# Decoder step on one core: conditioning groups 5 to 8 move from the prompt heads into the index stage

## The chip, the cores and the metric

The kernel runs on one core of one Trainium2 chip. The metric is the device time of one execution in microseconds (us); lower is better. Engines are named as in the profile: PE multiplies matrices, PEld is its loading of weights, DVE is the vector engine, ACT the scalar engine, POOL and SP here only start transfers (SPq is SP's sequencer, which issues DMAs). An execution is two layers, one after the other, with the same program.

## The reference, cut to what matters

Two layers of a decoder run for a prompt (512 tokens) and for a sample group (8 sequences of 4 new tokens, each with 2048 cached tokens in 16 pages). All arrays are float32. Of one layer, for both groups:

```python
mod = (c @ w_ada_l + b_ada_l).reshape(c.shape[0], N_MOD, -1)      # N_MOD = 9 groups of 1024 columns
sh1, sc1, gt1, sh2, sc2, gt2, sh3, sc3, gt3 = [mod[:, m][:, None, :] for m in range(N_MOD)]
f = swiglu(rms_norm(x, g[0]) * (1 + sc1) + sh1, w_gu[0], w_dn[0])
x = x + 0.5 * gt1 * rms_norm(f, g[1])
h = rms_norm(x, g[2]) * (1 + sc2) + sh2
xl, gl, q, k, v, qi, ki, wi = project(h, w_in_l, pos)
xc, new_buf = causal_conv(xl, conv_buf, cw, cb)
hs, hT = rg_lru(xc, h0, wa, ba, wx, bx, lam)
y_lru = (hs * jax.nn.gelu(gl.astype(F32))).astype(h.dtype)
y_att = attn_fn(q, k, v, qi, ki, wi)     # index scores, top-k keys, attention over the chosen keys
y = jnp.concatenate([y_lru, y_att.astype(h.dtype)], axis=-1) @ w_o
x = x + gt2 * rms_norm(y, g[3])
f = swiglu(rms_norm(x, g[4]) * (1 + sc3) + sh3, w_gu[1], w_dn[1])
x = x + 0.5 * gt3 * rms_norm(f, g[5])
```

`c` has one row for the prompt and one for each of the 8 sequences. The groups 5 to 8 of `mod` (gt2, sh3, sc3, gt3) are first read after the product with `w_o`, so they can be computed anywhere before it. The attention chooses 128 keys of a prompt query and 256 of a sample query by the index scores.

## The kernel before

Every engine has a program of its own, written out by hand in the order in which it runs; semaphores join them, and nothing is reordered by a planner. In a layer the stages are: groups 0 and 1 of the conditioning, first FFN (with groups 2 to 4 between its halves), input projection, index stage, prompt heads, sample softmax and values, output projection, second FFN.

**Conditioning.** A group is 1024 columns of `w_ada`, eight pieces of 128 columns. SP loads a piece (512 KB) into one of four weight buffers `wslot`, as soon as that buffer's last reader is done (`ada_used` or `w_split`). Four pieces are a round, so a group is two rounds. PE multiplies a piece in `ada_chunk` (eight products, into a quarter of one PSUM bank), DVE copies the four results of a round to `modT` in `ada_half`, PE transposes and sums them in `ada_transposes` (eight products for a group), and DVE adds the bias in `ada_bias`. The next round overwrites the same bank, so it waits for `ada_half`.

**Index stage.** The sample's keys are read in four chunks of 4 pages for each sequence, each chunk in two halves of 4 sequences. A half is 16 transfers of 96 KB (`load_page`): 10 from SP, 6 from POOL, each with the page number loaded from a table first. There are two buffers `kpage`, one for each half, so the loads of a half wait for the products of the same half of the chunk before (`kp_used`). PE multiplies a half in `page_products` (index products at L731, scores at L735) and sums a chunk's index heads in `chunk_sums` (L746). ACT reads the two results out of PSUM in `chunk_read` (L1071, L1072). In the middle stand the prompt's 12 index products (`DOTS`, PE L775, ACT L1096, DVE L1530), which lead to the prompt's top-k: 16 rounds of `max` and `match_replace` on DVE for three tiles (`top_rounds`, L1545, L1548). Then DVE copies the sample's scores (L1555 to L1561), and the heads start.

**Prompt heads.** For 4 tiles of 128 queries and 8 heads each, PE runs `scores` (L801), `transposes` (L811), `group_count` (L819) and `values` (L828), and after the last a conditioning piece (`ada_chunk`, L624): 32 heads, 32 pieces, groups 5 to 8. `ada_transposes` (L633) stands at the first head of tiles 1 to 3 and once behind the last head. DVE masks (L1608, L1612) and at the same time finds the sample's 256th score bit by bit (L1586, L1588, L1570), one bit for each head.

**POOL** loads, behind its part of the keys, the sample's values: 128 transfers of 64 KB into `vpage`. The sample's value products (L921) need the pages of sequences 0 to 3 in their first half and 4 to 7 in their second.

Of the kernel before, what the change touches and what calls it, by code (L numbers as in the profile page):

```python
# [22 lines left out]
ACT = mybir.ActivationFunctionType  # L23
AX = mybir.AxisListType

P = 128
# [173 lines left out]
def decoder(nc, a):  # L200

    with ExitStack() as ctx:
# [269 lines left out]
        def key_loads(eng, on_sp, l, pair):  # L472


            who, first, after, full = ((passed[0], 0, KEYS_SP, kp_full) if on_sp
                                       else (passed[2], KEYS_SP, PAGES, kp_full_pool))
            if isinstance(pair, int):

                hold(eng, who, dn_read.sem, dn_read.at(l, DC))
            for i in range(2):  # L480
                hold(eng, who, kp_used[i].sem, kp_used[i].at(l, pair))
                for n in range(first, after):
                    q, k = divmod(n, 4)
                    load_page(eng, a["key_pages"], l, pair * 4 + ((i * Q4 + q) * PAGES + k), kpage[i][:, q, k:k + 1, :],
                              full[i])
# [3 lines left out]
        def _(sp):  # L489
# [6 lines left out]
            with sp.Fori(0, DEPTH) as l:  # L496
# [54 lines left out]
                with sp.Fori(1, CHUNKS) as pair:  # L551
                    key_loads(sp, True, l, pair)
# [6 lines left out]
                pieces(ADA2, ada, first=5 * DC, rounds=RPF)  # L559
                pieces(ADA2, ada, first=5 * DC, start=RPF, rounds=3 * RPF)  # L560
# [10 lines left out]
        def _(pe):  # L571
# [97 lines left out]
            with pe.Fori(0, DEPTH) as l:  # L669
# [53 lines left out]
                def page_products(c, i):  # L723
# [4 lines left out]
                    pe.wait_ge(id_read.sem, id_read.at(l, c * 2 + (i + 1 - 2)))  # L728
                    hold(pe, passed[1], ks_read.sem, ks_read.at(l, c * 2 + (i + 1 - 2)))
                    for q in range(Q4):  # L730
                        mm(ps[q * CW:(q + 1) * CW, 4 + i, 0:2 * P].rearrange("p (k n) -> p k n", k=4),  # L731
# [48 lines left out]
                for i in range(2):  # L780
# [60 lines left out]
                for n in range(TILES * HEADS):  # L841
# [7 lines left out]
                    if i and hd == 3:  # L849
                        pe.wait_ge(ada_read.sem, ada_read.at(l, 5 + i))  # L850
# [15 lines left out]
                hold(pe, passed[1], modT_ready.sem, modT_ready.at(l, 2 * NMOD))  # L866
                ada_transposes(l, NMOD - 1, 0)
# [6 lines left out]
                pe.wait_ge(ada_read.sem, ada_read.at(l, NMOD))  # L874
# [70 lines left out]
        def _(sc):  # L945
# [80 lines left out]
            with sc.Fori(0, DEPTH) as l:  # L1026
# [38 lines left out]
                def chunk_read(c, i):  # L1065
# [5 lines left out]
                    act_fn(relu[:, i, :], ps[:, 4 + i, 0:2 * P], ACT.Relu).then_inc(id_read.sem, 1)  # L1071
# [19 lines left out]
                chunk_read(2, 0)  # L1091
# [6 lines left out]
                for c, i in ((2, 1), (3, 0), (3, 1)):  # L1098
                    chunk_read(c, i)
# [98 lines left out]
        def _(dve):  # L1198
# [6 lines left out]
            with dve.Fori(0, DEPTH) as l:  # L1205
# [290 lines left out]

                dve.wait_ge(root_b.sem, root_b.at(l, 1))
# [21 lines left out]
                v.tensor_copy(bias_p[:, 0, 0:P], tri)  # L1519

# [18 lines left out]
                def top_rounds(rounds):  # L1539


                    for _ in range(rounds):
# [272 lines left out]
```

## Time and profile before

| what | us |
|---|---|
| median of 3 runs | 2950.74 |
| lowest, highest | 2950.48, 2950.94 |
| the profiled execution, its own time | 2960.4 |
| its span in the profile | 2958.8 |

The profile is of one execution, which took 9.7 us longer than the median of the timed runs. Its times count from the start of its span. The page gives busy time and idle time of each engine; idle time of an engine that nobody waits for costs nothing, and a busy engine sets the end only where the next engine waits for it. In layer 1 the index stage runs from about 676 to 789 us and the heads from 789.57 to 946.7 us; layer 2 does the same some 1467 us later.

### The profile page before, as it was taken

What the parts mean: (1) busy time and instruction counts of PE and PEld (TensorE: products, weight loads), DVE (VectorE), ACT (ScalarE), POOL (GpSimd) and SP (SyncE); (2) the same over time, 40 slices, a digit from 0 to 9 for tenths busy, and PEclk for the clock granted to TensorE, in tenths of its full rate; (3) what the DMA queues carried; (4) which work ended last, traced back from release to release, by engine and by line L of the source; (5) the groups of instructions that cost most, each with busy time, mean ns of one, the idle gap of its engine ahead of it and who ended that gap; (6) DMA issues with size and microseconds to landing.
All of it is one profiled execution on the core that took longest, in us unless ns stands there. A gap on an engine that the chain in (4) does not pass through costs nothing.

```text
span 2958.8 us, 55908 instructions
## 1 busy us (share of the span) xinstructions
PE 2569.1 (87%) x20562; PEld 2357.8 (80%) x20562; DVE 1168.7 (39%) x2098; ACT 781.7 (26%) x1106; POOL 192.9 (7%) x361
## 2 busy tenths in 40 slices
PE   4999899795499879999979997988855997899997
PEld 4999799782276869999969996988723767799997
DVE  3333221465844353332243331133667443533322
ACT  2333122323121333322223320222221222333221
POOL 0000000002332000000000000000023320000000
PEclk8999899896555989999969996998965558899998
DMA  6233533223553212222253226233145521222222
GB/s 207 85 90 87 173 102 92 79 53 102 148 155 107 58 57 85 85 76 83 85 148 87 85 88 194 82 87 80 39 124 151 152 85 57 72 85 86 75 84 69
DMA packets 516995, 291.39 MB, mean 98 GB/s; under 512 B 20546, under 2 KB 510179, under 8 KB 516483
## 3 DMA queue, kind: packets, MB, share of 16 engines
q1 hardware_dynamic: 503938, 263.40, 30.7%
q0 software_dynamic: 12928, 26.38, 3.2%
q8 instruction: 68, 1.11, 0.2%
q14 instruction: 61, 0.49, 0.1%
HBM read 285.95 MB, written 3.77 MB: 98 GB/s over the span
## 4 chain that ended last, share of the span: by engine, by line
PE 82%; DVE 6%; issue 5%; DMA 3%; SPq 2%; ACT 2%; DVEq 0%; ACTq 0%
PE ps L613 65%; PE ps L624 3%; PE ps L801 3%; PE ps L828 3%; DMA sb_wslot<-w_ada 2%; PE ps L633 2%; PE ps L811 2%; PE ps L596 1%; DVE sb_x L1274 1%; ACT sb_h L964 1%; SPq L461 1%; PE ps L775 1%; DVE sb_h L1268 1%; SPq L463 1%; DVE sb_arena L1548 1%
## 5 line engine op out<-in xcount | busy, mean ns | idle before, releaser
L974 ACT ACTIVATE sb_w_hi<-sb_wslot 128x1024 fp32r<-128x1024 f32 (+2 forms) x322 | 333.0, 1037 | 1449.4 <-PE ps L613 1312.4
L613 PE MATMUL ps<-sb_h_lo,sb_w_hi 128*128 128x272 f32 x3360 | 697.2, 289 | 0.0
L1225 DVE TENSOR_TENSOR sb_w_lo_ffn<-sb_wslot,sb_w_hi 128x1024 fp32r<-128x1024 f32 (+1 forms) x272 | 324.1, 1194 | 778.9 <-ACT sb_w_hi L974 778.4
L613 PE MATMUL ps<-sb_h_hi,sb_w_hi 128*128 128x272 f32 x2816 | 585.7, 289 | 31.2 <-DVE sb_h_lo L1252 31.2
L613 PE MATMUL ps<-sb_h_hi,sb_w_lo_ffn 128*128 128x272 f32 x2816 | 585.3, 289 | 0.0
L613 PEld LDWEIGHTS ps<-sb_h_lo,sb_w_hi 128*128 128x128 f32 x3360 | 531.9, 190 | 0.0
L613 PEld LDWEIGHTS ps<-sb_h_hi,sb_w_hi 128*128 128x128 f32 x2816 | 445.7, 189 | 32.3 <-issue 32.3
L613 PEld LDWEIGHTS ps<-sb_h_hi,sb_w_lo_ffn 128*128 128x128 f32 x2816 | 442.3, 190 | 0.0
L613 PE MATMUL ps<-sb_act_hi,sb_w_hi 128*128 128x272 f32 x1408 | 295.3, 291 | 11.1 <-DVE sb_w_lo_ffn L1225 11.1
L613 PE MATMUL ps<-sb_act_lo,sb_w_hi 128*128 128x272 f32 x1408 | 294.0, 290 | 0.0
L613 PE MATMUL ps<-sb_act_hi,sb_w_lo_ffn 128*128 128x272 f32 x1408 | 293.7, 290 | 0.0
L613 PEld LDWEIGHTS ps<-sb_act_hi,sb_w_hi 128*128 128x128 f32 x1408 | 223.2, 191 | 11.7 <-DVE sb_w_lo_ffn L1225 11.7
L613 PEld LDWEIGHTS ps<-sb_act_lo,sb_w_hi 128*128 128x128 f32 x1408 | 223.0, 191 | 0.0
L613 PEld LDWEIGHTS ps<-sb_act_hi,sb_w_lo_ffn 128*128 128x128 f32 x1408 | 222.6, 190 | 0.0
L624 PE MATMUL ps<-sb_wslot,sb_cT 128*32 128x128 f32 x2304 | 142.8, 405 | 69.0 <-DMA sb_wslot<-w_ada 65.2
L463 POOL DMA_DIRECT2D sb_down<-key_pages x96 | 53.4, 556 | 1973.1 <-issue 1973.1
L1292 DVE SCALAR_TENSOR_TENSOR sb_tsil<-sb_tsil,ps 128x544 f32<-128x544 f32 x88 | 63.4, 721 | 275.5 <-PE ps L613 275.5
L624 PEld LDWEIGHTS ps<-sb_wslot,sb_cT 128*32 128x32 f32 x2304 | 86.6, 156 | 100.3 <-DMA sb_wslot<-w_ada 83.1
L1225 DVE TENSOR_TENSOR sb_w_lo_mid<-sb_wslot,sb_w_hi 128x1024 fp32r<-128x1024 f32 (+1 forms) x50 | 59.9, 1204 | 178.5 <-ACT sb_w_hi L974 178.5
L613 PE MATMUL ps<-sb_h_hi_mid,sb_w_hi 128*128 128x272 f32 x544 | 116.8, 296 | 15.6 <-DVE sb_h_lo L1252 15.6
L613 PE MATMUL ps<-sb_h_hi_mid,sb_w_lo_mid 128*128 128x272 f32 x544 | 113.9, 291 | 0.0
L613 PEld LDWEIGHTS ps<-sb_h_hi_mid,sb_w_hi 128*128 128x128 f32 x544 | 87.4, 192 | 17.1 <-issue 16.2
(248 smaller groups left out, 2759.7 us busy)
## 6 DMA issues: line engine op xcount, KB each, us to landing
sb_wslot<-ffn_w_gu SPq DMA_DIRECT2D x176, 512.0 KB, 3.7
sb_wslot<-w_ada SPq DMA_DIRECT2D x144, 512.0 KB, 4.6
sb_wslot<-ffn_w_down SPq DMA_DIRECT2D x64, 512.0 KB, 3.5
sb_wslot<-w_in SPq DMA_DIRECT2D x32, 512.0 KB, 3.8
sb_down<-key_pages SPq DMA_DIRECT2D x160, 96.0 KB, 2.0
sb_wslot<-ffn_w_down SPq DMA_DIRECT2D x32, 384.0 KB, 3.1
sb_down<-key_pages POOLq DMA_DIRECT2D x96, 96.0 KB, 2.3
sb_wslot<-w_out SPq DMA_DIRECT2D x16, 512.0 KB, 4.0
```

The lines of the kernel that those rows point to most:

```text
L461: page = eng.value_load(pages[0:1, bass.ds(seq_page, 1)], min_val=0, max_val=POOL - 1)
L463: eng.dma_start(dst.rearrange("p a n -> p (a n)"), src).then_inc(full.sem, 16)
L596: last = mm(ps[0:m, 2 * pair + b, 0:TH], weights[kc], moving[kc][:, b * TH:(b + 1) * TH], start=(kc == 0), stop=(kc == n - 1))
L613: last = mm(ps[:, 2 * pair + b, 0:TH], weights, moving[:, kc, b * TH:(b + 1) * TH], start=first, stop=final)
L624: last = mm(ps[g * CW:(g + 1) * CW, bank, i * P:(i + 1) * P], cT[:, kc, :], wslot[i][:, kc, :], start=(kc < P // CW), stop=(kc >= DC - P / ...
L633: last = mm(ps[:, bank, m * NC_:(m + 1) * NC_], modT[:, m, :], parts_sum, start=True, stop=True)
L801: mm(ps[:, 4 + n % 2, 0:(i + 1) * P], proj[half * HD:(half + 1) * HD, QQ + hd // 2, i * P:(i + 1) * P], head_keys(half, hd // (HEADS // NK ...
L811: last = nc.tensor.transpose(ps[:, 6 + n % 2, j * P:(j + 1) * P], prob[n % 2][:, j * P:(j + 1) * P], ident)
L828: last = mm(ps[:, 2 + i % 2, hd * HD:(hd + 1) * HD], probT[n % 2][:, j * P:(j + 1) * P], vtok[:, j, kv * HD:(kv + 1) * HD], start=(j == 0) ...
L974: act_fn(w_hi[s][:, 0:rows, 0:cols], wslot[i][:, 0:rows, 0:cols], ACT.Copy).then_inc(w_hi_done.sem, 1)
L1225: v.tensor_tensor(w_lo[s][:, 0:rows, 0:cols], wslot[i][:, 0:rows, 0:cols], w_hi[s][:, 0:rows, 0:cols].bitcast(F32), ALU.subtract).then_inc ...
L1292: v.scalar_tensor_tensor(tok2(tsil[:, i, :]), tok2(tsil[:, i, :]), 0.5, halves(2 * i + 1), ALU.mult, ALU.mult).then_inc(act_raw.sem, 1)
```

## The change

The conditioning pieces of groups 5 to 8 leave the heads. They stand as eight rounds in the index stage: on SP, one round of four pieces behind each half of the key loads (and the first behind chunk 0, the last behind the last half); on PE, between the page products; on DVE, round 0 between two steps of the recurrence, round 1 before the index sums, rounds 2 to 7 ahead of every third top-k round, the biases ahead of every sixth. POOL's program is the same. The index products of both halves now share bank 4, since bank 5 belongs to the rounds. The first half of chunk 2 moves behind the 12 index products on PE and ACT. The loop over chunks on SP is written out.

```diff
@@ SP
                 key_loads(sp, True, l, 0)
-                with sp.Fori(1, CHUNKS) as pair:
-                    key_loads(sp, True, l, pair)
+                def ada_round(r):
+                    for n in range(RING):
+                        piece(ADA2, r, n, rows(ada[:, :, (5 * DC + r * RING + n) * P:(5 * DC + r * RING + n + 1) * P]))
+                ada_round(0)
...
-                pieces(ADA2, ada, first=5 * DC, rounds=RPF)
-                pieces(ADA2, ada, first=5 * DC, start=RPF, rounds=3 * RPF)
+                for c in range(1, CHUNKS):
+                    for i in range(2):
+                        chunk_loads(sp, True, l, c, i)
+                        ada_round(c * 2 + i - 1)
+                ada_round(2 * CHUNKS - 1)
@@ PE, page_products
-                    pe.wait_ge(id_read.sem, id_read.at(l, c * 2 + (i + 1 - 2)))
+                    pe.wait_ge(id_read.sem, id_read.at(l, c * 2 + i))
@@ PE, index stage
+                def ada_round(r):
+                    if r:
+                        pe.wait_ge(modT_ready.sem, modT_ready.at(l, 2 * 5 + r))
+                    for n in range(RING):
+                        ada_chunk(l, ADA2, r, n, 5)
+                ada_round(0)
                 pe.wait_ge(wh_ready.sem, wh_ready.at(l, 1))
                 chunk_sums(0)
-                for i in range(2):
-                    page_products(1, i)
+                page_products(1, 0)
+                ada_round(1)
+                page_products(1, 1)
                 chunk_sums(1)
-                page_products(2, 0)
...
+                ada_transposes(l, 5, 3)
+                ada_round(2)
+                page_products(2, 0)
+                ada_round(3)
                 page_products(2, 1)
                 chunk_sums(2)
-                for i in range(2):
-                    page_products(3, i)
+                pe.wait_ge(ada_read.sem, ada_read.at(l, 5 + 1))
+                ada_transposes(l, 6, 3)
+                ada_round(4)
+                page_products(3, 0)
+                ada_round(5)
+                page_products(3, 1)
                 chunk_sums(3)
+                pe.wait_ge(ada_read.sem, ada_read.at(l, 5 + 2))
...
                 last.then_inc(idx_pe.sem, 1)
+                ada_transposes(l, 7, 4)
+                ada_round(6)
+                ada_round(7)
+                pe.wait_ge(ada_read.sem, ada_read.at(l, 5 + 3))
+                ada_transposes(l, 8, 4)
                 hold(pe, passed[1], ks_read.sem, ks_read.at(l, NSEQ))
+                pe.wait_ge(ada_read.sem, ada_read.at(l, NMOD))
@@ PE, heads
-                    if hd == 0 and i:
-                        pe.wait_ge(yt_read.sem, yt_read.at(l, i - 1))
-                        ada_transposes(l, 5 + i - 1, 1)
-                    if hd == 4:
-                        pe.wait_ge(modT_ready.sem, modT_ready.at(l, 2 * (5 + i) + 1))
-                    ada_chunk(l, ADA2, i * RPF, hd, 0)
@@ DVE
+                def ada_mid(r):
+                    ada_half(5 + r // 2, r % 2, ADA2, r + 1, 5)
+                ada_mid(0)
...
                 v.tensor_copy(bias_p[:, 0, 0:P], tri)
+                ada_mid(1)
...
-                    for _ in range(rounds):
+                    for r in range(rounds):
+                        if r % 6 == 0:
+                            ada_bias(5 + r // 6, 3 if r < 12 else 4)
+                        if r % 3 == 0:
+                            ada_mid(2 + r // 3)
```

On SP, behind the ten key pages of a half (here the first half of chunk 1), the program before goes on with the next page of the second half:

```order
L463 DMA sb_down<-key_pages 128x192
L461 TENSOR_LOAD sb_pages [waits kp_used1]
L461 ISA x2
L463 ISA
L463 DMA sb_down<-key_pages 128x192
```

The changed program has four pieces of `w_ada` between the two halves:

```order
L463 DMA sb_down<-key_pages 128x192
L155 REGISTER_ALU
L515 ISA [waits ada_used0,w_split0]
L515 DMA sb_wslot<-w_ada 128x8x128
L515 ISA [waits ada_used1,w_split1]
L515 DMA sb_wslot<-w_ada 128x8x128
L515 ISA [waits ada_used2,w_split2]
L515 DMA sb_wslot<-w_ada 128x8x128
L515 ISA [waits ada_used3,w_split3]
L515 DMA sb_wslot<-w_ada 128x8x128
L461 TENSOR_LOAD sb_pages [waits kp_used1]
```

So the keys of the next half are issued only when all four buffers of the round before have been read by PE. On DVE, between the last step of the index sums (L1536 before, L1565 in the changed file) and the first top-k round, the program before has nothing:

```order
L1536 TENSOR_TENSOR sb_arena<-sb_arena,sb_cst 128x128 [waits idx_sum]
L1536 TENSOR_TENSOR sb_arena<-sb_arena,sb_cst 128x128 x2
L155 REGISTER_ALU
L1545 MAX sb_arena<-sb_arena 128x8 [waits dve_step]
```

The changed program has the bias of group 5 and the copy of round 2 there, each with a wait for PE (`mod_pe`, `ada_used3`):

```order
L1565 TENSOR_TENSOR sb_arena<-sb_arena,sb_cst 128x128 [waits idx_sum]
L1565 TENSOR_TENSOR sb_arena<-sb_arena,sb_cst 128x128 x2
L1347 TENSOR_TENSOR sb_mod<-ps,sb_vec 128x72 [waits mod_pe]
L1340 REGISTER_ALU
L1341 COPY sb_modT<-ps 128x512 [waits ada_used3]
L155 REGISTER_ALU
L1578 MAX sb_arena<-sb_arena 128x8 [waits dve_step]
```

Such a pair, or the copy alone, comes again after every third top-k round, five more times. On PE, a head of tile 0 in the program before ends with a conditioning piece:

```order
L801 MATMUL ps<-sb_proj 128x128 [waits count_read,s_masked]
L811 MATMUL ps<-sb_cst,sb_arena 128x128 [waits t_read,s_exp]
L817 REGISTER_ALU
L819 MATMUL ps<-sb_small,sb_cst 128x1 [waits counted,s_masked]
L828 MATMUL ps<-sb_arena 128x64 [waits t_read]
L621 REGISTER_ALU
L624 MATMUL ps<-sb_wslot,sb_cT 32x128 [waits w_full1]
L624 MATMUL ps<-sb_wslot,sb_cT 32x128 x7
```

In the changed program the same head is:

```order
L837 MATMUL ps<-sb_proj 128x128 [waits count_read,s_masked]
L847 MATMUL ps<-sb_cst,sb_arena 128x128 [waits t_read,s_exp]
L853 REGISTER_ALU
L855 MATMUL ps<-sb_small,sb_cst 128x1 [waits counted,s_masked]
L864 MATMUL ps<-sb_arena 128x64 [waits t_read]
```

All 32 heads lose their piece in this way.

## Rows read from the trace of the kernel before

**Rows 1.** Windows: stretch, PE, PEld, DVE, ACT, POOL busy, PEclk, DMA share, GB/s

```profile
720.00:789.50 69.50, 28.37 (x104) 11.29 (x96) 56.35 (x166) 9.05 (x20) 20.63 (x38) 0.60 0.43 122
...
853.80:899.20 45.40, 45.40 (x256) 31.56 (x255) 18.09 (x63) 9.59 (x25) 16.83 (x32) 0.50 0.49 140
```

**Rows 2.** The chain that ended last, prompt heads: start, us, engine and line

```profile
795.65 1.01 PE ps L624 x16
...
798.54 1.01 PE ps L624 x16
...
816.95 3.32 PE ps L633 x16
...
921.65 1.01 PE ps L624 x16
...
927.74 1.01 PE ps L624 x16
```

**Rows 3.** Timeline of DVE, a head of tile 0: start, us, [idle before <-releaser]

```profile
797.57 0.29 DVE L1608 CUSTOM_DVE_ANT_0 sb_arena<-ps,sb_arena 128x128 f32<-128x128 f32 x1 [1.07 <-PE ps L801]
```

**Rows 4.** Timeline of DVE behind the last head

```profile
947.88 0.68 DVE L1317 COPY sb_modT<-ps 128x512 f32<-128x512 f32 x1
...
952.45 0.23 DVE L1323 TENSOR_TENSOR sb_mod<-ps,sb_vec 128x72 f32<-128x72 f32 x1 [3.89 <-PE ps L633]
952.60 0.15 DVE L1637 TENSOR_SCALAR sb_small<-ps 128x1 f32<-128x1 f32 x1
```

**Rows 5.** Timeline of PE, index stage and value products

```profile
688.60 3.59 PE L746 MATMUL ps<-sb_arena 128*32 128x256 f32 x8 [6.99 <-ACT sb_arena L1071]
...
705.03 1.08 PE L731 MATMUL ps<-sb_down,sb_arena 128*32 128x256 f32 x8 [9.00 <-DMA sb_down<-key_pages]
...
708.32 2.78 PE L746 MATMUL ps<-sb_arena 128*32 128x256 f32 x8 [0.50 <-ACT sb_arena L1071]
...
721.82 3.35 PE L775 MATMUL ps<-sb_proj 64*128 64x256 f32 x5
...
789.57 0.57 PE L801 MATMUL ps<-sb_proj 64*128 64x128 f32 x1 [26.61 <-DVE sb_y L1561]
...
974.21 0.31 PE L921 MATMUL ps<-sb_down,sb_h 128*32 128x128 f32 x3
```

**Rows 6.** Timeline of SP's issues: start, us of the issues together

```profile
679.79 12.16 SPq L463 DMA_DIRECT2D sb_down<-key_pages  x10
...
758.79 4.64 SPq L510 DMA_DIRECT2D sb_wslot<-w_ada  x4
...
760.35 1.60 SPq L510 DMA_DIRECT2D sb_wslot<-w_ada  x1
```

**Rows 7.** Windows of the first conditioning stage, columns as in rows 1

```profile
15.00:20.00 5.00, 1.08 (x16) 0.59 (x16) 0.00 (x0) 3.51 (x7) 0.00 (x0) 1.00 0.89 262
```

**Rows 8.** Timeline of DVE, top-k and behind it

```profile
740.21 1.47 DVE L1545 MAX8 sb_arena<-sb_arena 128x8 f32<-128x256 f32 x3
...
743.17 1.47 DVE L1545 MAX8 sb_arena<-sb_arena 128x8 f32<-128x256 f32 x3
...
787.69 0.90 DVE L1555 TENSOR_SCALAR sb_arena<-sb_arena 128x256 f32<-128x256 f32 x3
```

**Rows 9.** Timeline of POOL: last half of keys, first and last value page

```profile
743.47 0.54 POOL L463 DMA_DIRECT2D sb_down<-key_pages  x1 [12.79 <-issue]
...
753.90 0.54 POOL L463 DMA_DIRECT2D sb_proj<-v_cache  x1 [1.56 <-issue]
...
940.17 0.54 POOL L463 DMA_DIRECT2D sb_down<-v_cache  x1 [0.81 <-issue]
```

**Rows 10.** DMA issues, 640 to 960 us: count, KB each, us to landing

```profile
sb_down<-key_pages SPq DMA_DIRECT2D x60, 96.0 KB, 2.0
...
sb_down<-v_cache POOLq DMA_DIRECT2D x48, 64.0 KB, 2.2
```

**Rows 11.** Timeline of PE, conditioning of groups 2 to 4

```profile
330.91 1.95 PE L624 MATMUL ps<-sb_wslot,sb_cT 128*32 128x128 f32 x64
```

More of the change, by code:

```diff
@@ L472, in key_loads, with chunk_loads @@
         def key_loads(eng, on_sp, l, pair):
+            if isinstance(pair, int):
+                hold(eng, passed[0] if on_sp else passed[2], dn_read.sem, dn_read.at(l, DC))
+            for i in range(2):
+                chunk_loads(eng, on_sp, l, pair, i)
+        def chunk_loads(eng, on_sp, l, pair, i):
             who, first, after, full = ((passed[0], 0, KEYS_SP, kp_full) if on_sp
                                        else (passed[2], KEYS_SP, PAGES, kp_full_pool))
-            if isinstance(pair, int):
-                hold(eng, who, dn_read.sem, dn_read.at(l, DC))
-            for i in range(2):
[L481 to L485, printed above, removed]
+            hold(eng, who, kp_used[i].sem, kp_used[i].at(l, pair))
+            for n in range(first, after):
+                q, k = divmod(n, 4)
+                load_page(eng, a["key_pages"], l, pair * 4 + ((i * Q4 + q) * PAGES + k), kpage[i][:, q, k:k + 1, :],
+                          full[i])
         @block.sync
@@ L558, in _ @@
                         .then_inc(kv_stored.sem, 16)
-                pieces(ADA2, ada, first=5 * DC, rounds=RPF)
-                pieces(ADA2, ada, first=5 * DC, start=RPF, rounds=3 * RPF)
+                for c in range(1, CHUNKS):
+                    for i in range(2):
+                        chunk_loads(sp, True, l, c, i)
+                        ada_round(c * 2 + i - 1)
+                ada_round(2 * CHUNKS - 1)
                 pieces(OUT, w_out)
@@ L727, in page_products @@
                     pe.wait_ge(kp_full_pool[i].sem, kp_full_pool[i].at(l, (c + 1) * (PAGES - KEYS_SP)))
-                    pe.wait_ge(id_read.sem, id_read.at(l, c * 2 + (i + 1 - 2)))
+                    pe.wait_ge(id_read.sem, id_read.at(l, c * 2 + i))
                     hold(pe, passed[1], ks_read.sem, ks_read.at(l, c * 2 + (i + 1 - 2)))
                     for q in range(Q4):
-                        mm(ps[q * CW:(q + 1) * CW, 4 + i, 0:2 * P].rearrange("p (k n) -> p k n", k=4),
+                        mm(ps[q * CW:(q + 1) * CW, 4, i * 2 * P:(i + 1) * 2 * P].rearrange("p (k n) -> p k n", k=4),
                            qiS[:, i * Q4 + q, :, :].rearrange("p e c -> p (e c)"), kpage[i][:, q, :, P:KREC],
@@ L777, in _ @@
                 hold(pe, passed[1], relu_ready.sem, relu_ready.at(l, len(DOTS)))
+                ada_transposes(l, 5, 3)
+                ada_round(2)
+                page_products(2, 0)
+                ada_round(3)
                 page_products(2, 1)
                 chunk_sums(2)
-                for i in range(2):
-                    page_products(3, i)
+                pe.wait_ge(ada_read.sem, ada_read.at(l, 5 + 1))
[4 more added lines that the diff above has]
+                page_products(3, 1)
                 chunk_sums(3)
+                pe.wait_ge(ada_read.sem, ada_read.at(l, 5 + 2))
                 pe.wait_ge(new_read.sem, new_read.at(l, 1))
@@ L1070, in chunk_read @@
                         sc.wait_ge(chunk_sum.sem, chunk_sum.at(l, c))
-                    act_fn(relu[:, i, :], ps[:, 4 + i, 0:2 * P], ACT.Relu).then_inc(id_read.sem, 1)
+                    act_fn(relu[:, i, :], ps[:, 4, i * 2 * P:(i + 1) * 2 * P], ACT.Relu).then_inc(id_read.sem, 1)
                     act_fn(sS[:, i, c * 4 * P:(c + 1) * 4 * P], ps[:, 6 + i, :], ACT.Copy).then_inc(ks_read.sem, 1)
@@ L1090, in _ @@
                     chunk_read(1, i)
-                chunk_read(2, 0)
                 for k, (hd, i) in enumerate(DOTS):
@@ L1097, in _ @@
                         .then_inc(relu_ready.sem, 1)
-                for c, i in ((2, 1), (3, 0), (3, 1)):
+                for c, i in ((2, 0), (2, 1), (3, 0), (3, 1)):
                     chunk_read(c, i)
@@ L1552, in _ @@
                 top_rounds(SEL_P // 8)
+                ada_bias(NMOD - 1, 4)
                 st.need(st.n)
@@ L1620, in _ @@
                         tile_output(i - 1)
-                    if hd == 4:
-                        ada_half(5 + i, 0, ADA2, i * RPF + 1, 0)
-                    if i and hd == 0:
-                        ada_half(5 + i - 1, 1, ADA2, i * RPF, 0)
-                    if i and hd == 2:
-                        ada_bias(5 + i - 1, 1)
                 next_bound(BITS)
```

6 lines of the change are left out of this document (removed).

## The prediction

> **What bounds the kernel now.** I read the table by stage first. In the index stage (720 to 789.5 us) PE works 28.37 of 69.5 us and DVE 56.35; in the heads of tile 2 PE works 45.40 of 45.40 us, at a granted clock of 0.50, the lower of its two levels, 1.2 GHz [rows 1]. So the same engine has idle time in one stage and sets the pace in the next, and the change carries PE work from the second to the first. The chain of waits confirms the second half: the conditioning pieces of the heads lie on it, 1.01 us each, and a transposition of a group with 3.32 us [rows 2]. For the first half the timeline of PE shows what it waits for: 9.00 us for keys ahead of the second half of chunk 1, and 26.61 us for DVE ahead of the first score [rows 5]. What paces the keys is SP's issue, not the bandwidth: ten key pages take 12.16 us to issue, 12.6 with the step to the next one, and a page lands 2.0 us later [rows 6, 10], while the DMA engines are 0.43 busy [rows 1]. So there are two clocks in the index stage, SP's issue and DVE's top-k, and the moved work is tied to both.
>
> **What leaves the heads, per layer.** Pieces: in tiles 1 to 3 PE is saturated, so 24 pieces of 1.01 us give 24.2 us. In tile 0 the period of a head is 2.89 us (795.65 to 798.54) [rows 2], and DVE idles 1.07 us of it, waiting for PE's scores [rows 3]; without the piece DVE and the hand-offs become the limit, so the saving is between 0 and 1.01 us a head. I take 0.7, since most of that idle time is the piece: 5.6 us for eight (0 to 8.1). Transpositions: three of 3.32 us at the heads of tiles, 10.0 us. Behind the last head DVE's next step of the selection (952.60) stands behind the copy of a round and a bias that waits 3.89 us for PE [rows 4]; without these it follows at about 948.0: 4.6 us. Sum 44.4 us, bounds 38.8 and 46.9.
>
> **What enters the index stage, per layer.** The shared bank 4 makes the second index product of chunk 0 wait for ACT, about 4 us. Costed at nothing: the next sum stands 6.99 us behind ACT anyway [rows 5]; without that cover it would cost those 4 us once. Round 0 is loaded early and multiplied about there, and rounds 0 and 1 cost DVE a copy of 0.68 us each [rows 4], hidden by its later wait for the index products.
>
> From there I follow the chain (layer 1; layer 2 is alike). A round is four issues, 4.64 us [rows 6], and four pieces on PE at 1.01 us, 4.0 us.
> 1. The keys of chunk 1's second half, used at 705.03, are queued behind round 1 on SP: 709.7. Products, read and sums take 6.1 us (705.03 to 708.32 + 2.78) [rows 5]: 715.8. The 12 index products follow at 716.1 instead of 721.82, because chunk 2's first half no longer stands ahead of them: a gain of 5.7 us. DVE reached its first top-k round 18.4 us after that start (740.21 against 721.82) [rows 5, 8], and PE is done 1.5 us sooner: 733.
> 2. SP meanwhile issues round 2 and chunk 2's first half and is through at 725. Then it has to wait: round 3 needs the buffers of round 2, which PE reads only behind the index products and a transposition (733 + 3.3 + 1.0 for the first piece = 737.5). SP stands for 12.5 us with all later keys behind it. DVE, ready at 734.5, waits for the same round 2 until 740.6, with its whole top-k behind it.
> 3. From 737.5 SP is the chain: rounds 3, 4 and 5 and three halves of keys, 3 x (4.6 + 12.6) = 51.7 us: 789.2. Landed 791.2. Top-k needs 2.96 us a round, 8.9 for three [rows 8], less than SP's 17.2 us for a half and a round, so DVE waits at its copies.
> 4. Products and sums 6.1, the sample's last index product 0.3, transposition of group 7 3.3, round 6 on PE 4.0, copy 0.8, three top-k rounds 8.9, copy 0.7, then the last top-k round or the transposition of group 8 (3.3), bias 0.2: 818.9. From DVE's L1555 to the first score 1.9 us (787.69 to 789.57) [rows 5, 8]: 820.8.
> The heads start 31.2 us later; with some hand-offs of about 0.1 us I take 32.
>
> Bounds: if the higher clock were granted, a round would take 1.95 us (the 64 instructions of four pieces in 330.91's row) [rows 11] instead of 4.0, and the transpositions half: about 7 us less on this chain, +25. If SP is held at each piece until the transfer has moved, 512 KB at 262 GB/s is 2.0 us [rows 7] instead of 1.16: 3.4 us for each of rounds 1, 3, 4 and 5, +45.
>
> **Value pages.** POOL's last half of keys waits for the products of chunk 2's second half. These come at 754.7 + 2.0 + 2.8 = 759.5 instead of 743.47, so the value pages start 16 us later [rows 9]. The last is issued at 956.2 instead of 940.17 and lands at 959 [rows 9, 10]; the value products that need it stood at 974.21 [rows 5] and come 12.4 us earlier, at 961.8. Hidden, by under 3 us: a layer can gain only about 15 us before this becomes the wait, unless the pages are issued faster once no `w_ada` shares the engines.
>
> **The sum.** +32 - 44.4 = -12.4 us a layer, -24.8 in all. Against the profiled execution's 2960.4 us (span 2958.8) that is 2935.6; against the timed median, which is 9.7 us lower, 2926. I take 2927.
>
> **A rule on the clock.** The clock decides 7 us a layer in the index stage and more in the heads. The rows give 0.60 in the index stage and 0.50 in tile 2, where PE is busy all the time [rows 1]; so I price all moved work at the lower level. The Trainium skill, page "TensorE: Matmul & The Clock Gate", Part 1, says that the lower clock is the default and that a busy PE releases the throttle. Tile 2 contradicts it for this kind of work: busy for 45 us without a release. By the rule the fuller index stage would run at 2.4 GHz and the sum would be that of the second rival below.
>
> **The rivals.**
> *Slower: the queue.* SP's third piece in a row already took 1.60 us to issue instead of about 0.4 [rows 6]: the queue holds SP when much is under way. If keys, pieces and POOL's pages together flow at 150 GB/s, a half and a round (1.57 + 2.10 MB) take 24.5 us instead of 17.2, three and a third times on the chain: +24 us, the heads start 56 us later and the kernel takes 2974. It decides from a period of 21 us, 175 GB/s, at which index stage and heads cancel. For it: the index stage moves only 122 GB/s today [rows 1]. Against: that is with SP's issue as the limit, and conditioning alone flows at 262 [rows 7].
> *More gain: the clock.* If the fuller index stage gets the higher level, +25 instead of +32, and the heads, if they get it too, shrink further. Both run into the value pages: about 15 to 19 us a layer, 2916. For it: 0.60 in the index stage is a mixture, so the level is reached at times. Against: 0.50 throughout tile 2.
> *Nothing.* Pieces issued at 2.0 us each (+45) use up the 44.4: 2952. The same if tile 0 saves nothing and DVE waits some us more at each of six copies. The pieces then have only changed their place.
>
> **How the numbers follow.** Forecast (gain of 8 to 40 us) 0.56; the clock 0.12; nothing, 0.10; the queue 0.22. A measurement of this kernel can tell about 0.2%, 6 us, from no change. Faster 0.68, same 0.10, slower 0.22. The range takes in the value-page floor with a faster POOL at the low end (22 us a layer, 2907) and half of the queue's price at the high end (2962): 2906 to 2962. The forecast's own is 2911 to 2943.
>
> **What would show it.** Right: heads that are shorter by 40 to 45 us a layer at clock 0.50 without any PE wait for conditioning; the first score at about 821 us; SP waiting for PE's pieces at round 3 for over 10 us; DVE idle ahead of its copies by some 30 us in all; the first value page at about 770. Wrong, and how: SP's issue of a half and a round well above 17 us (the queue); a granted clock near 1.0 in the heads (the clock); a wait of the value products for `v_cache` (the pages are late); a PE idle in tiles 1 to 3 (then something else than PE paced the heads).

## The result, and the profile after

The changed kernel takes 2921.88 us (median of 4 runs, 2920.69 to 2923.27) against 2950.84 for the kernel before on the same chip: a ratio of 0.9898, with a 95% interval of 0.9877 to 0.992 (dividing the two medians gives 0.9902, well inside it). Predicted were 2927 us, with a range of 2906 to 2962. The profiled execution took 2920.69 us (span 2919.2), so here profile and timed runs agree. That of before lay 9.7 us above its median; a second one (e1 below) did not, so the two profiles differ by some 10 us more than the kernels do.

The windows of the changed kernel, columns as in rows 1, for the index stage from the first index product to the first score, then for 5 us in the middle of the index products, and for the heads of tile 3 (those of rows 1 are of tile 2):

```profile
713.90:808.60 94.70, 51.03 (x557) 30.39 (x556) 61.16 (x176) 9.05 (x20) 27.48 (x51) 0.71 0.74 221
...
715.00:720.00 5.00, 4.37 (x13) 2.03 (x13) 2.98 (x7) 2.73 (x6) 2.32 (x4) 1.00 0.66 197
...
881.65:925.60 43.95, 43.78 (x148) 31.28 (x148) 20.34 (x67) 11.46 (x26) 16.02 (x31) 0.50 0.16 46
```

The index stage now moves 221 GB/s instead of 122 at a granted clock of 0.71 instead of 0.60 [rows 1]; in layer 1's index products it is 1.00, the higher of the two levels. The heads are as they were, PE busy nearly all the time (43.78 of 43.95 us) at 0.50, but with 46 GB/s: their weights have gone, and there are fewer instructions to do. The timeline of PE, from the first page product to the end of a head of tile 0:

```profile
675.35 0.64 PE L743 MATMUL ps<-sb_down,sb_arena 128*32 128x256 f32 x8 [1.95 <-ACT sb_y L1087]
...
713.88 2.29 PE L796 MATMUL ps<-sb_proj 64*128 64x256 f32 x6
...
721.77 1.77 PE L796 MATMUL ps<-sb_arena,sb_proj 64*128 64x384 f32 x4 [0.27 <-ACT sb_arena L1120]
724.46 2.10 PE L645 MATMUL ps<-sb_cst,sb_modT 128*128 128x9 f32 x16 [0.93 <-ACT sb_arena L1120]
726.49 3.38 PE L636 MATMUL ps<-sb_wslot,sb_cT 128*32 128x128 f32 x64
...
747.45 1.08 PE L743 MATMUL ps<-sb_down,sb_arena 128*32 128x256 f32 x8 [8.35 <-DMA sb_down<-key_pages]
...
765.70 1.08 PE L743 MATMUL ps<-sb_down,sb_arena 128*32 128x256 f32 x8 [8.01 <-DMA sb_down<-key_pages]
...
782.29 1.08 PE L743 MATMUL ps<-sb_down,sb_arena 128*32 128x256 f32 x8 [8.31 <-DMA sb_down<-key_pages]
...
788.48 1.95 PE L645 MATMUL ps<-sb_cst,sb_modT 128*128 128x9 f32 x16
790.36 1.95 PE L636 MATMUL ps<-sb_wslot,sb_cT 128*32 128x128 f32 x64
...
802.74 3.59 PE L645 MATMUL ps<-sb_cst,sb_modT 128*128 128x9 f32 x16
808.66 0.57 PE L837 MATMUL ps<-sb_proj 64*128 64x128 f32 x1 [2.34 <-DVE sb_y L1595]
...
816.76 0.79 PE L837 MATMUL ps<-sb_arena,sb_proj 64*128 64x128 f32 x2
818.84 0.79 PE L837 MATMUL ps<-sb_proj 64*128 64x128 f32 x2
...
925.63 0.56 PE L890 MATMUL ps<-sb_small,sb_cst 128*128 128x1 f32 x2 [0.20 <-DVE sb_small L1660]
```

The first score comes at 808.66 instead of 789.57 [rows 5], no longer behind a wait of 26.61 us for DVE but of 2.34: PE itself is late, since behind the index products it waits over 8 us for keys three times. A head of tile 0 has a period of 2.08 us (816.76 to 818.84) instead of 2.89 [rows 2], and the count behind the last head stands at 925.63. The timeline of SP's issues in the same stage, and DVE's longest waits in its top-k:

```profile
712.22 11.18 SPq L463 DMA_DIRECT2D sb_down<-key_pages  x10
727.85 3.81 SPq L515 DMA_DIRECT2D sb_wslot<-w_ada  x4
732.58 13.14 SPq L463 DMA_DIRECT2D sb_down<-key_pages  x10
746.05 3.55 SPq L515 DMA_DIRECT2D sb_wslot<-w_ada  x4
...
769.01 11.40 SPq L463 DMA_DIRECT2D sb_down<-key_pages  x10
```

```profile
755.85 0.23 DVE L1347 TENSOR_TENSOR sb_mod<-ps,sb_vec 128x72 f32<-128x72 f32 x1 [6.85 <-PE ps L645]
...
774.05 0.69 DVE L1341 COPY sb_modT<-ps 128x512 f32<-128x512 f32 x1 [6.71 <-PE ps L636]
...
790.47 0.23 DVE L1347 TENSOR_TENSOR sb_mod<-ps,sb_vec 128x72 f32<-128x72 f32 x1 [6.85 <-PE ps L645]
```

SP stands from 723.4 (712.22 + 11.18) to 727.85, 4.4 us, and from there issues the keys and rounds almost without a gap; DVE's eight waits at copies and biases, of which these are the longest, sum to 28.7 us. Last, POOL's last half of keys, its first and its last value page, and the product that needs the last one, in layer 1 and in layer 2:

```profile
751.74 0.54 POOL L463 DMA_DIRECT2D sb_down<-key_pages  x1 [11.77 <-issue]
...
762.17 0.54 POOL L463 DMA_DIRECT2D sb_proj<-v_cache  x1 [1.56 <-issue]
...
947.96 0.53 POOL L463 DMA_DIRECT2D sb_down<-v_cache  x1 [0.81 <-issue]
```

```profile
950.63 0.29 PE L946 MATMUL ps<-sb_arena,sb_h 128*32 128x128 f32 x1 [3.56 <-DMA sb_down<-v_cache]
...
2397.85 0.42 PE L946 MATMUL ps<-sb_arena,sb_h 128*32 128x128 f32 x1 [7.14 <-DMA sb_down<-v_cache]
```

In the chain that ended last the page's transfer stands right ahead of it:

```profile
947.96 2.36 DMA sb_down<-v_cache
```

The value pages, hidden before [rows 5, 9], are now waited for: 3.6 us in layer 1, 7.1 in layer 2.

From the timelines of all profiles one table can be made. It counts from a layer's first page product, in us, each the mean of both layers: when the 12 index products start and how long they take; when the first score comes; how long the heads take, to the end of their last value product; the stall between the halves of the sample's value products (their gap, 0 where nothing is waited for); and when the output projection starts.

| kernel | products start | take | first score | heads | stall | output |
|---|---|---|---|---|---|---|
| before | 45.4 | 16.3 | 113.2 | 157.3 | 0 | 309.6 |
| before again (e1) | 45.3 | 16.3 | 113.0 | 157.4 | 0 | 308.6 |
| changed | 38.9 | 10.1 | 133.5 | 116.8 | 5.7 | 291.5 |
| changed again (e13) | 38.6 | 12.7 | 134.0 | 116.7 | 7.6 | 293.6 |
| pages on SP (e2) | 38.5 | 11.1 | 133.2 | 116.9 | 0 | 284.0 |
| no rounds (e3) | 33.0 | 10.5 | 95.0 | 116.8 | 23.9 | 272.3 |
| move only (e12) | 35.4 | 12.5 | 99.4 | 157.4 | 0 | 295.1 |
| rounds only (e7) | 52.3 | 16.3 | 133.7 | 116.8 | 6.0 | 291.9 |
| copies on ACT (e8) | 40.5 | 11.5 | 135.6 | 116.7 | 0 | 286.0 |
| rounds by ACT, pages on SP (e6) | 36.3 | 11.2 | 111.5 | 116.8 | 0 | 262.2 |
| rounds and copies on ACT (e9) | 36.5 | 9.7 | 117.1 | 116.8 | 0 | 267.4 |
| rounds by ACT alone (e10) | 36.2 | 10.4 | 110.0 | 116.7 | 18.0 | 281.1 |
| e6 with the old place (e11) | 42.5 | 12.9 | 111.0 | 116.8 | 0 | 261.8 |

### The profile page after: what moved, and what is told of

It reads as the page before. It is cut to its first block, busy times and chain, and to the rows that moved or that the text cites. A ratio compares the mean times of both kernels' runs of the same rounds, so it can differ in the third digit from the quotient of the medians.

```text
span 2919.2 us, 55697 instructions
## 1 busy us (share of the span) xinstructions
PE 2539.1 (87%) x20562; PEld 2343.7 (80%) x20562; DVE 1169.0 (40%) x2098; ACT 781.6 (27%) x1106; POOL 192.8 (7%) x361
## 4 chain that ended last, share of the span: by engine, by line
PE 72%; issue 9%; POOLq 4%; DVE 4%; DMA 3%; SPq 3%; POOL 2%; ACT 2%; ACTq 0%; DVEq 0%
PE ps L625 66%; POOLq L461 3%; DMA sb_wslot<-w_ada 2%; POOLq L463 1%; PE ps L645 1%; PE ps L636 1%; PE ps L608 1%; DVE sb_x L1298 1%; ACT sb_h L989 1%; SPq L463 1%; DVE sb_h L1292 1%; SPq L461 1%; POOL sb_down L463 1%; POOL sb_arena L463 1%; SPq L515 1%
## 5 line engine op out<-in xcount | busy, mean ns | idle before, releaser
L625 PE MATMUL ps<-sb_act_hi,sb_w_hi 128*128 128x272 f32 x1408 | 294.9, 291 | 11.1 <-DVE sb_w_lo_ffn L1249 11.1
L636 PE MATMUL ps<-sb_wslot,sb_cT 128*32 128x128 f32 x2304 | 124.1, 373 | 101.5 <-DMA sb_wslot<-w_ada 97.6
L625 PE MATMUL ps<-sb_h_hi_mid,sb_w_hi 128*128 128x272 f32 x544 | 116.7, 296 | 15.6 <-DVE sb_h_lo L1276 15.6
```

The source lines that it names most:

```text
L625: last = mm(ps[:, 2 * pair + b, 0:TH], weights, moving[:, kc, b * TH:(b + 1) * TH], start=first, stop=final)
L636: last = mm(ps[g * CW:(g + 1) * CW, bank, i * P:(i + 1) * P], cT[:, kc, :], wslot[i][:, kc, :], start=(kc < P // CW), stop=(kc >= DC - P / ...
```

## The experiments

**e1, the kernel before once more.** No edit.

> The kernel before, unchanged, once more. If the 9.7 us by which its profiled execution lay above its timed ones were chance, this profile has a span of about 2949 us (2946 to 2952), and the index stages or heads are shorter somewhere than in the first profile; then the heads or the index stage of the first profile must not be used to the microsecond. If profiling itself adds them, the span is again about 2959 us and every stage is as before within 1 us. The timed ratio is 1.000 within 0.002 by either.

2952.12 us, 0.9999 (0.9984 to 1.0014); the profile's span is 2951.5. So the extra time was chance. Its place can be named in part: of 7.3 us, 1.9 lie in layer 1's stages of the table, and 4.6 between the two layers' stages, where the change touches nothing. The stages of before can be used as they stood in the rows.

**e2, value pages on two queues.** 32 of the 128 value pages are issued by SP.

```diff
@@ SP, behind the last round
+                hold(sp, passed[0], kp_used[1].sem, kp_used[1].at(l, 4))
+                for s in range(V_POOL, NSEQ):
+                    load_pages(sp, a["v_cache"], l, s * PAGES, 0, PAGES, vpage[s], vp_full[s])
@@ POOL
-                for s in range(NSEQ):
+                for s in range(V_POOL):
```

> The changed kernel, with the value pages of the last two sequences (32 of 128) issued by SP behind round 7 instead of by POOL. Theory, value pages: they are the new wait; POOL's part ends 32 x 1.46 = 47 us sooner, the waits of the value products for v_cache (3.6 us in layer 1, some 9 us in layer 2) are gone: about 2910 us, a ratio of 0.986. Rival, the pages are limited by their transfer or their buffers and not by POOL's issue, or another wait stands close behind: 2919 to 2923 us, 0.990. Rival, the 32 pages hold up the output weights on SP's queue: 2925 us or more.

2910.95 us, 0.9871 (0.9844 to 0.9899), and no stall is left. The value pages were the wait: the stalls that are gone were 3.6 and 7.1 us, and the medians differ by 11 us (the intervals of the two ratios overlap, so the times alone would not show it). A second queue for a quarter of the issues was enough, so it was their issue on one queue that made them late.

**e3, no rounds.** The four groups are left out, and zeros stand in their place in the modulation; the shared bank and the new place of the index products stay.

> The changed kernel without conditioning groups 5 to 8 (their weights are not loaded, not multiplied and not transposed; zeros stand in their place in the modulation). Theory, SP's issue and DVE's copies make the index stage longer: without the rounds it goes back below that of the kernel before, since the index products keep their earlier place: from the first page product to the first score 104 to 108 us (before 113, changed 133.5); the heads keep 117 us; the end is then set by the value pages, which start some 10 us sooner than in the changed kernel: about 2900 us (2890 to 2906). On the clock: if the rounds between are what kept the index products at the higher clock, these 12 take about 17 us again as in the kernel before; if their place is, about 10 us. Rival, the rounds are hidden and the longer stage comes from the shared bank or the order of the page products: 125 us or more to the first score, 2915 us or more.

2881.91 us, 0.977 (0.9743 to 0.9798). This is below the 2890 to 2906 that were expected. The first score comes after 95 us, earlier than either theory had it, with 18 us less than before, and 4 less than with the move alone and no shared bank (e12, below); so the shared bank costs nothing that shows, and the rounds cost the index stage 38.5 us (133.5 - 95.0). The index products take 10.5 us without any round (granted clock 0.85 and 1.00 in the two layers, 0.50 in the kernel before): the higher clock has to do with their place, not with the rounds. The end is later than the shorter stage would allow, since the value products wait:

```profile
935.57 0.42 PE L917 MATMUL ps<-sb_arena,sb_h 128*32 128x128 f32 x1 [23.20 <-DMA sb_down<-v_cache]
```

**e4, the move alone.** The kernel before, with one line moved on PE and the same on ACT.

```diff
@@ PE
                 chunk_sums(1)
-                page_products(2, 0)
...
                 hold(pe, passed[1], relu_ready.sem, relu_ready.at(l, len(DOTS)))
+                page_products(2, 0)
                 page_products(2, 1)
```

> The kernel before with one thing of the change: chunk 2's first half of page products stands behind the 12 index products instead of ahead of them. Theory, the index products waited for those keys: they start 7 to 10 us sooner in a layer, DVE's top-k follows, and so do the heads; two layers give 14 to 20 us: about 2932 us (0.993 to 0.995). Rival, the index products or the top-k wait for something else (copies on DVE) or the later keys come late in place of it: 2948 to 2953 us, 1.000. On the clock: 17 us for the 12 products if it is the rounds that raise it in the changed kernel, about 10 if it is their place.

2917.77 us, 0.9898 (0.9866 to 0.993), the same ratio as the whole change. But the profile showed that in layer 1 the heads took 146 us instead of 157, because the granted clock rose for their last 13 us:

```profile
777.20:905.00 127.80, 126.48 (x772) 89.27 (x772) 56.89 (x211) 27.59 (x85) 46.86 (x88) 0.50 0.53 153
...
910.00:923.40 13.40, 13.40 (x142) 9.69 (x134) 8.74 (x29) 5.13 (x12) 4.59 (x9) 0.99 0.64 188
```

So it was run again (e12), beside the changed kernel (e13) on one chip.

> The kernel before with only chunk 2's first half behind the index products, once more and longer, beside the changed kernel on one chip. If the rise of the clock to the higher level late in the heads of layer 1 of its first profile was chance, its heads take 157 us in both layers, it comes out 5 to 10 us longer than the changed kernel (0.991 to 0.993 of the kernel before). If not, the two are equal again within 3 us.

> The changed kernel once more, on the chip of the run before: 0.990 of the kernel before (0.988 to 0.992); the index stage of 133 to 135 us from the first page product to the first score, the heads of 117 us and the stalls of the value products (4 to 8 us) as in its first profile.

The move alone takes 2927.66 us, 0.9924 (0.9896 to 0.9951), with heads of 157.4 us in both layers; so the rise of the clock did not come from the program. Whether it goes by the execution or by the chip is not shown: three of the four executions of e4 took 2916 to 2918 us, and all six of e12, on another chip, 2925 to 2929. The changed kernel takes 2924.24 us, 0.9918 (0.9889 to 0.9946), 3.4 us less, where 5 to 10 were expected. The intervals lie on each other: the move of one half of page products brings about as much as the whole change. Its two rows say how:

```profile
713.73 2.29 PE L774 MATMUL ps<-sb_proj 64*128 64x256 f32 x6
...
777.99 0.57 PE L801 MATMUL ps<-sb_proj 64*128 64x128 f32 x1 [10.28 <-DVE sb_y L1560]
```

The products start 10 us sooner and take 3.8 us less (granted clock 0.71), and DVE, which is what PE waits for ahead of the first score, passes all of it on: 99.4 instead of 113.2.

**e7, the rounds alone.** The changed kernel, with the index products back behind chunk 2's first half; round 2 and the transposition of group 5 go ahead of them with it.

```diff
@@ PE
                 chunk_sums(1)
+                ada_transposes(l, 5, 3)
+                ada_round(2)
+                page_products(2, 0)
...
-                ada_transposes(l, 5, 3)
-                ada_round(2)
-                page_products(2, 0)
                 ada_round(3)
```

> The changed kernel with the 12 index products back behind chunk 2's first half (and behind round 2 and the transposition of group 5, which stand ahead of that half on SP). Theory, the new place of the index products is worth as much here as alone: they start 56 us after the first page product instead of 39; the top-k then waits for fewer rounds (about 17 us instead of 29), the first score comes at 140 to 145 us instead of 133.5, and the value pages are no longer waited for: 2922 + 2 x (9 - 5.7) = 2929 us (2924 to 2940). So the rounds by themselves would bring the kernel before 10 to 27 us, and their gain and that of the new place don't add up. Rival, the place is indifferent once the rounds stand there, because the keys and rounds behind set the end: 2917 to 2923 us.

2916.38 us, 0.9883 (0.9856 to 0.991): the rival. The products start 13 us later than in the changed kernel and take 6 us more, and the first score comes at the same 133.7 us. SP's issues show why:

```profile
726.14 11.59 SPq L463 DMA_DIRECT2D sb_down<-key_pages  x10
746.32 3.59 SPq L515 DMA_DIRECT2D sb_wslot<-w_ada  x4
```

Here SP is ahead, then stands 8.6 us for the buffers of round 4, and goes on at 746.32; in the changed kernel it stood 4.4 us a round earlier, and issued this round at 746.05. Counted from the layer's first page product that is 72.9 and 70.7 us, and from there on the two stay within about 2 us. So the move brings 24 us by itself (e12) and the rounds 34, and both together 28 to 29.

**e8, DVE's waits taken away.** On top of e2: ACT copies rounds 2 to 7, and the four biases stand behind the top-k, which then waits for no round, nor PE for a bias.

```diff
@@ ACT
-                for c, i in ((2, 0), (2, 1), (3, 0), (3, 1)):
+                for n, (c, i) in enumerate(((2, 0), (2, 1), (3, 0), (3, 1))):
+                    act_copy(2 + n)
                     chunk_read(c, i)
+                act_copy(6)
+                act_copy(7)
@@ DVE
-                        if r % 6 == 0:
-                            ada_bias(5 + r // 6, 3 if r < 12 else 4)
-                        if r % 3 == 0:
-                            ada_mid(2 + r // 3)
...
-                ada_bias(NMOD - 1, 4)
+                dve.wait_ge(mod_pe.sem, mod_pe.at(l, NMOD))
+                for g in range(5, NMOD):
+                    ada_bias(g, 3, 5 * NS + (g - 5) * DC * NC_)
```

> The kernel with 32 value pages on SP (2911 us), and the copies of rounds 2 to 7 made by ACT, the four biases behind the top-k (the transpositions write columns of their own in bank 3), so that DVE's top-k waits for no round. Theory, DVE's 28.7 us of waits are the shadow of SP's pace: PE is done with round 7 and the last transposition only 131 us after the first page product whatever DVE does, so the first score gains 2 to 5 us: 2901 to 2907 us. Rival, the wait of DVE for the rounds (and of the rounds for DVE's copies) is what makes the stage long: the first score comes at about 105 us, the kernel takes 2855 to 2870 us.

2905.69 us, 0.9839 (0.9809 to 0.9869); against e2's 0.9871 (0.9844 to 0.9899) no difference that can be told. DVE now waits once, behind its finished top-k:

```profile
807.81 0.65 DVE L1357 TENSOR_TENSOR sb_mod<-ps,sb_vec 128x72 f32<-128x72 f32 x4 [32.28 <-PE ps L649]
```

The 28.7 us of waits were a shadow, as the theory had it; they moved to one place, and the first score did not come sooner (135.6, against 133.2 in e2), not even by the 2 to 5 us expected.

**e6, SP's issue taken away.** On top of e2: ACT issues rounds 1 to 7, each ahead of its next read.

```diff
@@ SP
                         chunk_loads(sp, True, l, c, i)
-                        ada_round(c * 2 + i - 1)
-                ada_round(2 * CHUNKS - 1)
@@ ACT
+                def act_round(r):
+                    for n in range(RING):
+                        sc.wait_ge(ada_used[n].sem, ada_used[n].at(l, r + ADA2.ada0[n]))
+                        m = 5 * DC + r * RING + n
+                        sc.dma_start(wslot[n][:, 0:DC, 0:P], ada[:, :, m * P:(m + 1) * P].rearrange(
+                            "a (c p) n -> p (a c) n", p=P)).then_inc(w_full[n].sem, 16)
...
                 for i in range(2):
+                    act_round(1 + i)
                     chunk_read(1, i)
```

> The kernel with 32 value pages on SP (2911 us), and conditioning rounds 1 to 7 issued by ACT instead of SP, each ahead of ACT's next read of index products. Theory, SP's issue paces the index stage: the key halves follow each other by 12.6 us instead of 17.2; three halves lie behind the index products, so the first score comes up to 14 us sooner after the first page product (133 on the mean of its two layers becomes 119): 2884 us, 0.977. Rival, the DMA engines pace it: a half and a round are 3.67 MB, 14 to 15.5 us at the 236 to 260 GB/s of that stage: 2 to 3 us a half, 2895 to 2900 us. Rival, ACT's reads now stand behind its issues, 4.6 us each time: no gain, 2908 us or more.

2859.14 us, 0.9688 (0.966 to 0.9715): more than any theory gave it. The first score comes at 111.5 us, 22 sooner than in e2 and sooner than before the change, although all eight rounds lie ahead of it. SP's row is now

```profile
690.53 69.47 SPq L464 DMA_DIRECT2D sb_down<-key_pages  x52
```

that is 13.4 us for ten pages. SP issues its last key page 81.9 us after the first page product (760.00, from 678.14), in the changed kernel 105.1 us after it (780.41): what has gone from between the keys are five rounds of 3.6 to 4.8 us and SP's wait for their buffers, where the theory counted only the three rounds behind the index products. This run takes issue and wait away together and does not tell them apart. Windows of 30 us, one of e6 and the fullest in the index stage of the changed kernel's layer 1, show that the DMA engines carry both at once:

```profile
735.00:765.00 30.00, 17.97 (x256) 9.77 (x248) 29.61 (x89) 2.62 (x6) 10.74 (x20) 0.78 1.11 345
...
777.85:807.85 30.00, 16.50 (x188) 11.05 (x188) 20.55 (x64) 0.87 (x2) 11.22 (x21) 0.67 0.89 267
```

345 GB/s, where the expectation's rival had set 236 to 260 as a limit. That rate had been SP's, not the DMA engines'. Over the whole stage from the first index product to the first score the rates differ less, 240 GB/s against 221.

**e10, which of the two edits.** The changed kernel with rounds by ACT, and all value pages on POOL:

> The changed kernel with rounds 1 to 7 issued by ACT, all 128 value pages again on POOL. Theory, value pages: the first score comes at about 111 us after the first page product as in the kernel with both edits, but the last value page lands 267 us after it (POOL's first at 78, then 186 for all), and the second half of the value products needs it at 251: a stall of some 16 us a layer, 2859 + 32 = 2891 us; so of the 63 us that both edits bring together against the changed kernel (2922), this one alone brings half. Rival, the pages were only a small wait (3.9 and 7.5 us, as in the changed kernel): 2870 us.

2899.45 us, 0.9822 (0.9782 to 0.9863): the first score at 110.0 us, and a stall of 18.0. Both of these numbers of the theory hold within 2 us; the time came out 8 us above its 2891. By the medians, against the changed kernel, the pages on SP bring 11 us by themselves (e2), the rounds by ACT 22, and both together (e6) 63.

**e9, both of ACT's tasks.** The edits of e6 and e8 together:

> Both: rounds 1 to 7 issued by ACT and the copies of rounds 2 to 7 made by ACT, 32 value pages on SP. Theory, SP's issue first, then DVE's waits: the keys come every 12.6 us, so the last half is multiplied about 100 us after the first page product, rounds 6 and 7 and the last transposition follow by 112 to 116, and the first score by 118: 2880 us, little below the kernel with the rounds alone on ACT. Rival, DMA engines: the first score at 125 or more, 2895 us. If DVE was the wait: 105, 2855 to 2865 us.

2875.53 us, 0.9751 (0.9722 to 0.978). The first score comes at 117.1 us, as the first theory said, 5.6 later than with rounds by ACT alone. The trace says where most of it is lost in layer 1: ACT issues a round only behind its copy of the round before, here the last one:

```profile
775.03 0.60 ACT L1133 ACTIVATE sb_modT<-ps 128x512 f32<-128x512 f32 x1 [7.09 <-PE ps L638]
775.16 3.79 ACTq L1118 DMA_DIRECT2D sb_wslot<-w_ada  x4
```

That is 99.8 us after layer 1's first page product. In e6, with the copies on DVE, the same round is issued after 95.8 us:

```profile
773.92 3.77 ACTq L1121 DMA_DIRECT2D sb_wslot<-w_ada  x4
```

**e11, the old place again, with SP out of the way.** e6, with the index products behind chunk 2's first half as in e7:

> The kernel with rounds by ACT and 32 value pages on SP (2859 us), and the 12 index products back behind round 2 and chunk 2's first half. Theory, the place of the index products counts where DVE's top-k and not SP's issue sets the end of the index stage: here DVE waits for rounds only some 7 us, so products that start 14 us later and run 5 us longer at the lower clock bring the first score from 111 to about 124 us: 2884 us (2875 to 2892). Rival, the place is indifferent wherever the rounds stand in the index stage, as in the run with rounds only: 2856 to 2863 us.

2865.4 us, 0.9713 (0.9672 to 0.9754): not told apart from e6, and the first score comes at 111.0 us. The rival was the nearer; the theory failed in both its sizes. The products start only 6 us later, since keys come faster; and DVE, which in e6 waited 9.1 and 6.9 us for rounds (layers 1 and 2), waits for none here. What the later start costs, those waits had cost.

## Why the prediction was right, and where not

**Heads.** Predicted -44.4 us a layer. Layer 1: from the first score to the count behind the last head 117.0 us instead of 157.1, and from there to the spread of the mask 3.7 instead of 8.7: -45.1. Tile 0 saved 0.8 us a head (0.7 taken).

**Index stage.** Predicted +32, measured +20.3 (133.5 against 113.2); the second profiles of both kernels give +21.0 (134.0 against 113.0). Item 1 was near: products at 713.88 for 716.1. Item 3 was near: from SP's round 3 to the last half of keys 52.6 us for 51.7. The step that failed is item 2, "SP stands for 12.5 us with all later keys behind it". In layer 1 it stood 4.4, because the index products took 9.7 us (713.88 to 723.54) and the transposition 2.1, not 17 and 3.3: they ran at the higher clock. So SP went on at 727.85 instead of 737.5, which is 9.7 of the 12 us.

Of the four layers of the changed kernel that were profiled, this one lies farthest from the prediction. In layer 2 and in both layers of e13 the products took 10.5, 12.8 and 12.6 us, and SP stood 6.8, 9.2 and 9.5 us; in layer 1 of e13:

```profile
711.45 11.39 SPq L463 DMA_DIRECT2D sb_down<-key_pages  x10
732.08 4.06 SPq L515 DMA_DIRECT2D sb_wslot<-w_ada  x4
```

Even so the first score came 133.3, 133.6, 134.7 and 133.4 us after the first page product, 10 to 11.5 us sooner than predicted (820.8 - 676.0 = 144.8). Counted in this way, SP's round 3 came 9.0, 5.9, 3.8 and 5.0 us sooner. The rest is item 4: from the end of the last keys' issue to the first score 28.3, 26.7, 26.4 and 26.4 us for 31.6, since the transposition of group 7 and round 6 took 1.95 us each (788.48, 790.36 in the timeline above), not 3.3 and 4.0. So the error is one choice in two items, to price all moved work at the lower level; "+25" in the bounds was the nearer price, and the measured one is below it. (Two of the sums are off in the last digit, 737.5 for 737.3 and 818.9 for 818.8.) By the rule that the prediction cited from the Trainium skill (page "TensorE: Matmul & The Clock Gate", Part 1: the low clock is the default, a busy PE releases the throttle) the fuller stage would be the faster one. The index stage went that way, from 0.60 to 0.71 (0.65 in e13); the heads contradict it again, at 0.50 with PE busy nearly all the time.

**Value pages.** "Hidden, by under 3 us", with a floor at a gain of about 15 us a layer. The last page landed 8.7 us sooner than predicted (947.96 + 2.36 for 959), but the product that needs it was ready 14.7 us sooner (950.63 - 3.56 for 961.8); the margin of 2.8 us was used up. The floor was right: with it lifted (e2) some 11 us come free in all, and with no rounds in the index stage (e3) 24 us a layer are lost to it.

**Sum.** -12.4 us a layer predicted, -14.5 timed (by the table -18.1 between the first profiles of both kernels, -15.0 between the second ones). The index stage was 11 to 12 us better than thought, and 6 to 8 us of that were lost again to the pages; two errors of opposite sign brought the total within 0.2%, which is luck. The rival "more gain: the clock" had both of these errors the right way round, the higher level in the index stage and then the value pages, at 2916 us; the measured time lies half way between it and the forecast of 2927. A higher level in the heads, which it also allowed for, did not come: they stayed at 0.50.

**The signs.** Of the five signs of being right, two came: heads shorter by 45 us a layer at 0.50, and DVE idle ahead of its copies for 28.7 us. Three did not: the first score at 808.7 us for 821, SP's wait at round 3 of 4.4 to 9.5 us for over 10, the first value page at 762.2 for 770. One sign of being wrong came, the wait of the value products for `v_cache`.

**What the prediction didn't ask.** It counted the earlier index products as 5.7 us of one chain. By themselves they bring 14 us a layer (e12), as DVE's chain then sets the stage: from the end of the products to the first score it takes 51.4 to 51.6 us in before, e3 and e12 alike. The rounds by themselves bring 17.7 by the profile (e7: 291.9 against 309.6). Together they bring 15 to 18, and not 32, because with the rounds on its queue SP's issue is the longer chain and hides when the products start (e7 against the changed kernel), DVE's waits being its shadow (e8). Of the rivals, "the queue", which was to decide from 175 GB/s downward, did not come: the stage moved 221 GB/s.

What stays open: why the products get the higher clock, for all or part of their time, when they start 33 to 43 us after the first page product (9.7 to 14.1 us, granted clock 0.67 to 1.00) and the lower one all the time when they start at 45 or 52 (16.3 us, 0.50), with or without rounds ahead; and how much of SP's 23 us in e6 was issue and how much waiting for buffers.

## What to carry to other kernels

When work moves into a stage "with idle time", ask who issues its data: eight rounds cost this stage 38 us behind the keys on SP's queue, and 16 when ACT issued seven of them. Time the parts of a change one by one; two parts that shorten different chains of one stage don't add up. And a transfer that is hidden by a few us is the next wait as soon as the change works.

## What was not expected of the hardware

One queue's issue had looked like a limit of bandwidth: in layer 1's index stage of the changed kernel, with SP issuing both kinds, no 30 us moved more than 267 GB/s, while 30 us of e6, with ACT issuing the pieces, moved 345. And the clock granted to the same instructions is not fixed by the program: heads that took 157.3 to 157.4 us in every other layer of before, e1, e4 and e12 rose from 0.50 to 0.99 for their last 13 us in one layer of e4, and took 146.2.
